# Twenty-four unread products of 512 columns in TensorE's waits of the routing

## The edit

Four groups of products are added to the routing, 8 + 4 + 4 + 8 of them. Each multiplies the first 128x128 block of the high activations with the first 512 columns of the first expert's high weights, and writes a bank that a later product starts anew, so nobody reads the result. One wait is added, for the high part of that weight unit.

```diff
                 transposes(5, 0, h_ready, 3 * TT + 1)
                 eng.wait_ge(router_ready, 1)
+                def in_between(n, bank):
+
+
+                    for _ in range(n):
+                        mm(ps[:, bank, :], actT_hi[:, 0, 0:P], w_hi[Unit(MOE0).split][:, 0:BANK], start=True, stop=True)
+
+                eng.wait_ge(unit_hi, MOE0 + 1)
                 def count(bank, of, t, first, last):
                     return mm(ps[:, bank, 0:E], of[:, :], chosen[:, t, :], start=first, stop=last)
 
@@ -1487,15 +1494,19 @@
                                       start=(k == a == 0), stop=(k == KD - 1 and a == 1))
                     last.then_inc(logits_done, 1)
                     if t == 0:
+                        in_between(8, 1)
                         transposes(5, 1, h_ready, 3 * TT + 2)
+                        in_between(4, 3)
 
                 eng.wait_ge(chosen_ready, 1)
                 count(0, before, 0, True, True)
                 count(1, ones, 0, True, False)
                 count(COUNT_BANK, ones, 0, True, False)
+                in_between(4, 3)
                 eng.wait_ge(chosen_ready, 2)
                 count(1, before, 1, False, True)
                 count(COUNT_BANK, ones, 1, False, True).then_inc(count_done, 1)
+                in_between(8, 3)
```

## The computation

```python
def moe_ffn(h, router, we1, we3, we2):
    logits = (h @ router).astype(jnp.float32)
    top_vals, top_idx = lax.top_k(logits, TOP_K)
    top_w = jax.nn.softmax(top_vals, axis=-1)
    combine = jnp.sum(jax.nn.one_hot(top_idx, N_EXPERTS, dtype=jnp.float32) * top_w[..., None], axis=-2)
    out = jnp.zeros_like(h)
    for e in range(N_EXPERTS):
        out = out + combine[..., e:e + 1] * swiglu(h, we1[e], we3[e], we2[e])
    return out

def reference(x, ...):
    for layer in range(DEPTH):                       # 2
        x = x + token_mixer(rmsnorm(x, norm1[layer]), *mixer_params[layer])
        h = rmsnorm(x, norm2[layer])
        if layer % 2 == 0:
            x = x + swiglu(h, *dense_params[layer // 2])
        else:
            x = x + moe_ffn(h, *moe_params[layer // 2])
    return rmsnorm(x, final_norm)
```

## Baseline

| what | before |
|---|---|
| median of three runs | 1521.48 us |
| profiled execution's own time | 1519.95 us |
| its span | 1518.1 us |
| PE (TensorE) busy | 1469.3 us (97%) |
| DVE (VectorE) busy | 1216.1 us (80%) |
| ACT (ScalarE) busy | 1004.1 us (66%) |
| granted TensorE clock, mean | 0.991 |

### Profiler output for the unedited kernel

One profiled execution on the slowest core, in us unless ns is written; L12 is line 12 of the kernel. 1 busy time (PEld: TensorE's weight loads), 2 busy tenths in 40 slices (PEclk: granted clock), 3 DMA queues, 4 the chain that ended last, 5 costly groups with the idle time before them and its releaser, 6 DMA issues.

```text
span 1518.1 us, 19375 instructions
## 1 busy us (share of the span) xinstructions
PE 1469.3 (97%) x6716; PEld 1210.5 (80%) x6716; DVE 1216.1 (80%) x995; ACT 1004.1 (66%) x825; POOL 190.7 (13%) x182
## 2 busy tenths in 40 slices
PE   6999899999999889999999999999999999999996
PEld 5887688887887678888888888888888888888885
DVE  5798554447788678888888888888888888888887
ACT  4775443334685447777777777777777777777774
POOL 2790100001592000000000000000000000000000
PEclk9999999999999989999999999999999999999999
DMA  9555465545554469999999999999999999999993
GB/s 354 194 178 167 154 205 185 191 167 180 194 194 140 172 245 371 378 362 391 388 340 396 392 362 375 391 369 366 390 373 365 392 370 362 395 382 350 386 374 139
DMA packets 192570, 458.47 MB, mean 302 GB/s; under 512 B 7472, under 2 KB 9568, under 8 KB 192528
## 3 DMA queue, kind: packets, MB, share of 16 engines
q1 hardware_dynamic: 188720, 445.15, 81.0%
q0 software_dynamic: 3808, 12.77, 2.8%
HBM read 450.02 MB, written 7.86 MB: 302 GB/s over the span
## 4 chain that ended last, share of the span: by engine, by line
PE 89%; DVE 6%; ACT 4%; issue 1%; DMA 0%; ACTq 0%; SPq 0%; DVEq 0%
PE ps L1248 28%; PE ps L1250 28%; PE ps L1249 28%; DVE w_lo L799 2%; PE ps L1426 2%; ACT w_hi L515 2%; DVE h L820 1%; PE ps L1300 1%; DVE newton L814 1%; ACT h L523 1%; DMA gain<-in_l_norm 0%; ACT actT_hi L530 0%; PE ps L1506 0%; PE ps L1516 0%; ACT b_tok L737 0%
## 5 line engine op out<-in xcount | busy, mean ns | idle before, releaser
L799 DVE TENSOR_TENSOR w_lo<-raw,w_hi 128x2048 fp32r<-128x2048 f32 x419 | 961.7, 2306 | 242.7 <-ACT w_hi L515 240.6
L515 ACT ACTIVATE w_hi<-raw 128x2048 fp32r<-128x2048 f32 x421 | 805.9, 1916 | 267.6 <-PE ps L1250 266.0
L1248 PE MATMUL ps<-w_hi,actT_hi 128*128 128x512 f32 (+1 forms) x1440 | 567.1, 394 | 10.8 <-DVE w_lo L799 8.0
L1250 PE MATMUL ps<-w_hi,actT_lo 128*128 128x512 f32 (+1 forms) x1440 | 559.3, 388 | 0.0
L1249 PE MATMUL ps<-w_lo,actT_hi 128*128 128x512 f32 (+1 forms) x1440 | 558.4, 388 | 0.0
L1248 PEld LDWEIGHTS ps<-w_hi,actT_hi 128*128 128x128 f32 x1440 | 271.3, 188 | 68.9 <-DVE w_lo L799 9.7
L1250 PEld LDWEIGHTS ps<-w_hi,actT_lo 128*128 128x128 f32 x1440 | 271.0, 188 | 56.4
L1249 PEld LDWEIGHTS ps<-w_lo,actT_hi 128*128 128x128 f32 x1440 | 271.6, 189 | 52.8
L1248 PE MATMUL ps<-w_hi,branch_hi 128*128 128x512 f32 x600 | 236.3, 394 | 2.7 <-DVE w_lo L799 1.5
L1250 PE MATMUL ps<-w_hi,branch_lo 128*128 128x512 f32 x600 | 234.1, 390 | 0.0
L1249 PE MATMUL ps<-w_lo,branch_hi 128*128 128x512 f32 x600 | 233.8, 390 | 0.0
(11 more groups left out here) (166 smaller groups left out, 489.0 us busy)
## 6 DMA issues: line engine op xcount, KB each, us to landing
raw<-in_l_moe_w SPq DMA_DIRECT2D x336, 1024.0 KB, 7.3
raw<-in_l_w_in SPq DMA_DIRECT2D x36, 1024.0 KB, 5.2
raw<-in_l_ffn_w SPq DMA_DIRECT2D x33, 1024.0 KB, 5.0
raw<-in_l_w_o SPq DMA_DIRECT2D x8, 1024.0 KB, 4.9
raw<-in_l_w_b SPq DMA_DIRECT2D x4, 1024.0 KB, 4.9
raw<-in_l_w_a SPq DMA_DIRECT2D x4, 1024.0 KB, 4.8
gain<-in_l_norm POOLq DMA_DIRECT2D x3, 512.0 KB, 4.8
sum_rows<-x POOLq DMA_DIRECT2D x3, 512.0 KB, 6.3
```

The source lines that it names most:

```text
L515: nc.scalar.activation(w_hi[u.split][:, :], raw[u.raw][:, :], ACT.Copy).then_inc(unit_hi, 1)
L799: nc.vector.tensor_tensor(w_lo[u.split][:, :], raw[u.raw][:, :], w_hi[u.split][:, :], ALU.subtract).then_inc(unit_lo, 1)
L1248: mm(dst, act_hi, wh, start=start, stop=False)
L1250: return mm(dst, act_lo, wh, start=False, stop=stop)
```

## A guess before measuring

TensorE waits on short VectorE and ScalarE work in the routing, at a falling clock. Second tile's transposes 0.5 + router products 1.0 + gather 2.6 + first expert 1.8 = 5.9 us off 1521.48: about 1515.5 us, range 1512 to 1520 us.

## Measured

Change in run time: -0.15%.

The changed kernel takes 1518.12 us (median of 18 runs, 1516.10 to 1520.66) against 1520.26 us before (18 runs, 1517.90 to 1521.71). The ratio is 0.9985, 95% interval [0.9978, 0.9992]: faster by 0.15%, about 2.1 us, and so within the 0.3% that the forecast counts as no change. The profiled execution took 1519.15 us with a span of 1517.3 us; TensorE is busy for 1474.3 us instead of 1469.3 us, and the mean granted clock is 0.993 instead of 0.991.

What follows compares the result with a forecast made beforehand.

Steps and rivals of the forecast that it cites:

- the likeliest case: Whole kernel: faster by more than 0.3%, given a chance of 0.6.
- the rival of the forecast: Routing: small products still dominate, the clock falls in one stretch; 2 to 3 us gain remain, 1519 us; within 0.3%: 0.36.
- the path: Behind the routing: TensorE is busy without gaps, so the 5.9 us gain should reach the kernel's end.
- the gather: Gather of 6.30 us, about 5.2 us of it at half clock, was to shrink by 2.6 us.
- the condition that the clock holds: Routing: at full clock the 24 added products fit the waits and cost almost nothing, 0.23 us each; gain 5.9 us.
- what the router products gave: Second tile's sixteen router products: 1.8 us rather than 3.59 us, of which only about 1.0 us counts.
- 1.8 us from the first expert's opening products: First expert's start: nine opening products at 0.23 us instead of 0.43 us give 1.8 us.

## Review

### Why the prediction was right on the mechanism and too large in size

**What was measured.** With the 24 products the kernel takes 1518.12 us against 1520.26 us, ratio 0.9985 [0.9978, 0.9992]. The forecast was 1515.5 us with a range of 1512 to 1520 us, a gain of 5.9 us. The time lies in the range; the gain is a good third of the forecast one, and the likeliest case, faster by over 0.3%, did not come. What came is the rival of the forecast, a clock that falls anyway in some stretch, with 2 to 3 us left. The time came nearer than the gain, and that is luck: the forecast started from 1521.48 us, the median of three runs, 1.2 us above that of eighteen.

**The main cause.** The products give TensorE work in its waits, and its clock is at the 2.4 GHz level for more of the routing: between 518 and 552 us the mean granted clock rose from 0.70 to 0.80 in the profiled executions. It is the columns that do it: with 16 columns instead of 512 in the same 24 places the clock stayed at 0.70, though TensorE was busy for nearly as long (29.8 of 34 us against 30.6), and the time at 1520.57 us, ratio 0.9997 [0.9989, 1.0006].

**Right: the path.** That TensorE has no gaps behind the routing, so that what the routing gains reaches the end, held. TensorE is busy 936.0 of the 938 us from 552 to 1490 us in both traces. From the expert's thirteenth product to the end of the span the profiled executions of all eight kernels tried here took 968.8 to 969.1 us, and a kernel with two more waits filled, 1516.27 us, kept about 4.4 us of gain to the end.

**Right: the gather.** It was to lose 2.6 us; it went from 6.30 to 3.73 us in the profiled execution. With the last eight products left out it took 6.30 us again.

**Wrong: the condition that the clock holds.** The sum took the full clock for all four groups, at which the unread products were to cost almost nothing. In the profiled execution this condition failed. The clock still fell, first near 525 us and again near 531 us, each time after sixteen router products of 16 columns. Unread products then ran at 0.43 us. The first eight put the second tile's transposes 0.6 us behind h, the second four made VectorE wait 0.93 us for the counts, and the last eight held the gather back by 1.56 us: about 3.1 us against the gather's 2.6 us and what the router products gave. With the last eight alone no gain showed over all runs, 1520.79 us, ratio 0.9995 [0.9987, 1.0004], although the gather took 3.58 us in the profiled one. The first three groups alone gave 1518.83 us, ratio 0.9988 [0.9978, 0.9997].

Where the clock held, the products did cost almost nothing. With six more unread products ahead of the slots (the step between the gather and the first expert), the clock stayed up behind 530 us in the profiled execution: VectorE did not wait for the counts, and TensorE waited 0.45 us for the selection instead of being late. From the first transposes to the expert's thirteenth product that execution took 25.34 us, against 29.95 us before and 29.06 us with the change: 4.6 us of the 5.9 us. So the forecast's terms were of about the right size together, and it was the condition that failed.

**Wrong: 1.8 us from the first expert's opening products.** The change leaves the 1.4 us between the gather and the slots empty, and the clock fell again behind them: the first twelve products took 4.46 us before and 4.43 us after. With six unread products in that wait and four ahead of the router products they took 2.88 us, so the term was about right in size (1.6 us) and wrong in its condition. The empty wait does not decide it alone: with the four ahead of the router products only, and this wait empty, the twelve took 2.87 us.

**The size differs from execution to execution.** The runs' times follow their mean granted clock: the changed kernel took 1516.10 to 1516.83 us in the six runs at 0.995 to 0.996 that were fastest, and 1520.35 and 1520.66 us in the two at 0.992. Of 31 runs of the kernel before, the four at 0.992 took 1518.00 to 1518.63 us. At the same mean clock the changed kernel is thus some 2 us longer, which fits unread products standing on its path. Not all of the spread comes from the routing: in four of the eight profiled executions the clock also fell ahead of it, in code that no kernel changed, and the routing started 1.4 to 2.0 us later. The Trainium skill, in TensorE: Matmul & The Clock Gate, section Part 1: The HAM clock gate, says that the same kernel shows a different number of slow products from run to run, as the chip's gating does not start with the kernel; the runs agree, with mean clocks from 0.992 to 0.996 for one program.

**What stays open.** How the missing 3.8 us divide between the wait ahead of the router products and the one ahead of the slots: filling one alone gave 1517.15 and 1517.58 us, with intervals that overlap each other and the change's. Why the clock falls in one execution and holds in the next is not shown. No profiled execution kept the full clock through the whole routing; the highest mean between 518 and 552 us was 0.95.

### What to carry to other kernels

Unread products can keep TensorE's clock up for more of a chain of short waits: 24 products of 512 columns did so here, 24 of 16 columns brought nothing that the runs show. Count each group at the half-clock price too (0.43 instead of 0.23 us per product here) and look at what waits behind it, because the group stood on the path in the executions in which the clock had fallen, and not where it stayed up. And follow the clock to the end of the stage: behind a wait of 1.4 us left empty the next twelve products ran for 4.43 us, and where the clock held for 2.87 us. Where the effect is smaller than the spread of one program, compare many runs, and read from a trace the length of the changed stage and not only that of the span.

### What the runs showed of the hardware

The clock fell without a long idle gap. In the kernel before the longest idle time of TensorE around the fall was 2.02 us, and in the changed kernel TensorE was busy for all of 522 to 526 us and the granted clock of the last two of these was 0.58; ahead of it stood a wait of 1.07 us and sixteen products of 16 columns. The Trainium skill, in TensorE: Matmul & The Clock Gate, section HAM oscillation — how this bites in real kernels, puts the fall down to long idle gaps. In the changed kernel no gap between 518 us and the fall was longer than those 1.07 us, and the measurement decides. A busy TensorE in the profile is therefore no sign of a clock that holds. The sixteen products alone did not bring it down either: with four unread products in the wait of 1.07 us, the clock stayed at 1.00 past this place in the profiled executions of both kernels that had them, and fell only at about 531.4 and 532.1 us, as worked out from the means of windows of 2 us.

The same program spread over some 4.5 us in 18 runs (1516.10 to 1520.66 us), in step with its mean granted clock, twice the effect that was to be measured. A single profiled execution (from the first transposes to the expert's thirteenth product on the chain 548.43 - 519.37 = 29.06 us, against 549.27 - 519.32 = 29.95 us before, so 0.9 us less) would have understated it.
